# Three moves in the order of a two-block layer: gates of the first token tile head by head, the memory's norm eight pairs later, GpSimd's pooled means five pairs later

## The diff under test

Heads 2 to 5 of tile 0 each get a batch of gates of their own, where heads 2 and 3, and 4 and 5, shared one. This adds two batches: two exponentials on ScalarE and twelve small VectorE steps. The norm of the memory rows starts at pair 56, the key and value products at pair 64, where they stood at 48 and 56. GpSimd starts the pooled means of pass 0 when it issues pair 188, where it started them at 183; the attention on the other engines stays at 183 (`T["at"]`), and the last of the eight products that feed the means (`in2`) is read out by ScalarE at pair 182. Pass 1 (`s` = 1) isn't woven in.

```diff
-            batches_of = [((0, 1), (1, 2), (2, 4), (4, 6), (6, 8)), ((0, 2), (2, 4), (4, 8)), ((0, 4), (4, 8)), ((0, 4), (4, 8))][tt]
+            batches_of = [((0, 1), (1, 2), (2, 3), (3, 4), (4, 5), (5, 6), (6, 8)), ((0, 2), (2, 4), (4, 8)), ((0, 4), (4, 8)), ((0, 4), (4, 8))][tt]
...
-        T_NM, T_KV = 48, 56
+        T_NM, T_KV = 56, 64
+        ISSUED_AHEAD = 5
         T = {"n1": 131, "pg": 137, "e": 148, "f": 152, "n2": 156, "in2": 162, "at": 183, "o2": 218, "n3": 229, "mq": 235, "ma": 246,
              "mo": 257, "n4": 268}
...
         def mid_gpsimd(eng, s):
-            due = T["at"]
+            due = T["at"] + ISSUED_AHEAD
             steps_ = 0
             yield due
             if s == 0:
```

## The program it belongs to

```python
def peer(n, w_q, sub_keys, expert_u, expert_v):     # 8 heads, 128 keys, top 16
    ...
    vals, ci = lax.top_k(cand, TOPK)
    ...
    idx = (e1 * N_KEYS + e2).reshape(t, PEER_HEADS * TOPK)
    gates = jax.nn.softmax(vals.astype(jnp.float32), axis=-1)
    def block(args):
        xb, ib, gb = args
        ug = expert_u[ib]
        act = jax.nn.gelu(jnp.einsum("td,tkd->tk", xb, ug)) * gb
        vg = expert_v[ib]
        return jnp.einsum("tk,tkd->td", act, vg)

# in the second block
pooled = multiscale_pool(u)                         # trailing means minus the token
x = x + memory_cross_attention(rmsnorm_2(x, g_mem_q[l]), rmsnorm_2(mem, g_mem_kv[l]), ...)
```

## Baseline

| | before |
|---|---|
| median of 3 runs | 3129.66 us (3124.13 to 3129.86) |
| profiled execution | 3125.79 us, span 3123.5 us |
| gathers issued (L1751) | x512, the first at 193.5 us, the last at 1642.9 us |
| busy: TensorE, VectorE, ScalarE, GpSimd | 2523.4, 1384.0, 703.6, 707.0 us |
| GB/s, slices 9 to 12 of 40 (78 us each) | 421 421 422 419 |
| GB/s, slices 5, 7 and 17 | 356, 369, 369 |

### One profiled run, no edit

One profiled execution on the slowest core, in us unless ns is written; L12 is line 12 of the kernel. 1 busy time (PEld: TensorE's weight loads), 2 busy tenths in 40 slices (PEclk: granted clock), 3 DMA queues, 4 the chain that ended last, 5 costly groups with the idle time before them and its releaser, 6 DMA issues. The chain is left out here.

```text
span 3123.5 us, 33331 instructions
## 1 busy us (share of the span) xinstructions
PE 2523.4 (81%) x12787; PEld 1181.4 (38%) x12787; DVE 1384.0 (44%) x3094; ACT 703.6 (23%) x1957; POOL 707.0 (23%) x632
## 2 busy tenths in 40 slices
PE   8997795785556768567779978769999999999994
PEld 4453341341112324223337766623333333333331
DVE  3955675667778776565542152241111111111113
ACT  1232232322223232452232170101010100000001
POOL 0213333434444343644330011100000000000002
PEclk9998997996777889788899998989999999999997
DMA  5239999999999999999995363199999999999996
GB/s 190 108 131 414 356 407 369 409 421 421 422 419 410 421 405 411 369 420 421 421 421 202 136 203 91 70 386 404 417 404 413 411 410 412 407 420 406 407 411 261
DMA packets 151648, 1096.29 MB, mean 351 GB/s; under 512 B 17632, under 2 KB 24288, under 8 KB 53728
## 3 DMA queue, kind: packets, MB, share of 16 engines
q0 software_dynamic: 79232, 556.31, 43.8%
q1 hardware_dynamic: 63968, 526.82, 42.4%
q10 hardware_dynamic: 8288, 11.02, 1.0%
HBM read 1063.14 MB, written 30.93 MB: 350 GB/s over the span
## 5 line engine op out<-in xcount | busy, mean ns | idle before, releaser
L2063 PE MATMUL banks<-arena,spare 128*64 128x512 f32 x2048 | 626.5, 744 | 429.0 <-ACT spare L1970 423.4
L1881 DVE SCALAR_TENSOR_TENSOR arena<-arena 128x1024 f32<-128x1024 f32 x512 | 627.9, 1229 | 430.0 <-DMA arena<-in_expert_uv,picked 422.0
L1751 POOL DMA_INDIRECT arena<-in_expert_uv,picked x512 | 576.2, 1125 | 888.6 <-PE banks L2063 686.5
L2316 PE MATMUL banks<-arena,aT 128*64 128x512 f32 (+1 forms) x4032 | 614.5, 505 | 26.5 <-DMA arena<-in_expert_w 25.9
L2063 PEld LDWEIGHTS banks<-arena,spare 128*64 128x64 f32 x2048 | 146.4, 159 | 823.5 <-ACT spare L1970 590.4
L2316 PEld LDWEIGHTS banks<-arena,aT 128*64 128x64 f32 (+1 forms) x4032 | 212.5, 126 | 402.7 <-issue 354.9
L2640 DVE TENSOR_SCALAR aT<-banks 128x512 f32<-128x512 f32 (+1 forms) x49 | 30.2, 616 | 626.3 <-PE banks L2334 626.3
L2328 PE MATMUL banks<-arena,aT 128*64 128x512 f32 (+1 forms) x2016 | 304.0, 501 | 0.7 <-DMA arena<-in_expert_w 0.5
L2256 POOL DMA_INDIRECT picked<-moe_rows,extra x32 | 30.5, 955 | 1019.8 <-PE banks L2302 936.8
L1959 ACT ACTIVATE spare<-spare 128x2 f32<-128x2 f32 x256 | 52.0, 203 | 894.0 <-DVE arena L1881 884.3
L1141 PE MATMUL banks<-aT,arena 128*128 128x256 f32 x768 | 179.6, 392 | 1.6 <-DVE aT L1106 1.6
(11 more groups left out here) (318 smaller groups left out, 2164.3 us busy)
## 6 DMA issues: line engine op xcount, KB each, us to landing
arena<-in_expert_w SPq DMA_DIRECT2D x192, 2048.0 KB, 36.0
arena<-in_mid_w SPq DMA_DIRECT2D x58, 1024.0 KB, 4.8
arena<-in_w_q SPq DMA_DIRECT2D x8, 2048.0 KB, 27.6
expert_rows<-aT ACTq DMA_DIRECT2D x70, 128.0 KB, 9.2
arena<-in_expert_uv,picked POOLq DMA_INDIRECT x512
expert_rows<-h SPq DMA_DIRECT2D x8, 1024.0 KB, 14.9
arena<-in_w_in SPq DMA_DIRECT2D x3, 2048.0 KB, 14.7
arena<-in_w_out SPq DMA_DIRECT2D x2, 2048.0 KB, 7.8
```

The lines of the kernel that those rows point to most:

```text
L1751: eng.indirect_dma_start(places[place_of[n]], None, uv_rows, bass.IndirectOffsetOnAxis(ap=eidx[:, n:n + 1], axis=0))\
L1881: nc.vector.scalar_tensor_tensor(out=u, in0=u, scalar=1.0, in1=twice[tt % 2][:, n % 2, :], op0=ALU.mult, op1=ALU.mult, accum_out=dots[:, k ...
L2063: mm = nc.tensor.matmul(bank[g * HALF:(g + 1) * HALF, sum_bank[tt] + half, :], diag[:, (n + g) % NDIAG, :], places[place_of[n + g]][:, D + ...
L2316: mm = nc.tensor.matmul(bank[tile, b_, 0:width], xT[:, c % 2 * 4 + k, r0:r0 + nrows], w[:, k * D + lo:k * D + lo + width], start=c % 2 == ...
```

## Forecast, written ahead of the run

The gathers were taken to bound the kernel, at about 421 GB/s. Losses of 8.4 + 1.7, 4.5 and 6.2 + 1.4 us make 22.2 us, less 1 us for added work, giving 3108.5 us, 3101 to 3118 in 8 of 10 cases.

## Measured

Run time went down by 0.56%.

The changed kernel takes 3108.58 us (median of 5, 3107.94 to 3112.07); the kernel before, on the same chip, 3124.13 us (median of 5, 3122.37 to 3129.86). The ratio is 0.9944 with a 95% interval of 0.9934 to 0.9955, which is 17.5 us of 3124.13 (14 to 21 us); the two medians by themselves are 15.6 us apart. The profiled executions differ by 17.1 us in span (3123.5 to 3106.4).

The account below looks back on a forecast made before the run.

Parts of the forecast that it names:

- Gates: At head 2's gate in tile 0: ending ScalarE's 8.7 us wait regains 8.4 + 1.7 us of lost DMA time.
- Norm: At the memory rows' norm: ending ScalarE's 23.8 us wait regains only 4.5 us, most being filled with needed loads.
- Means: At GpSimd's pooled means of pass 0: ending its 15.7 us wait for ScalarE's copy regains 6.2 + 1.4 us.
- Carried to the end: Behind the last gather: everything waits for the gather stage to end, so it moves up by as much.

## Review

### Why the prediction was right, and where one of its terms was not

The main cause is shown: the change takes away three stalls of the gathers, and the time falls by what the DMA engines had lost in them, less what is lost again among the means. With only the gates of heads 2 to 5 made singly the kernel took 3118.54 us against 3128.1, with only the memory's norm eight pairs later 3123.99, with only GpSimd's means five pairs later 3123.18: 9.6, 4.1 and 4.9 us, 18.6 together, where the whole change gave 17.5 by its ratio (0.9944, 0.9934 to 0.9955) and 15.6 by its medians. The forecast was 21.2. The last gather starts at 1625.0 us instead of 1642.9.

- **Gates (priced at 10.1 us): held.** ScalarE waited 8.7 us for the gate of head 2, because one batch held it until head 3 had been searched. With single batches the loss between 320 and 360 us (the time that the DMA engines lose there against their full rate of 421 GB/s) went from 11.4 to 1.4 us.
- **Norm (priced at 4.5 us, not at the 23.8 us of ScalarE's wait): held.** With the norm alone the kernel was 4.1 us faster. For 20 us of the wait for the memory rows the DMA engines had moved 410 and 402 GB/s, bytes that had to be moved anyway; the largest loss was the 231 GB/s behind it. From 480 to 600 us the loss went from 9.9 to 3.8 us.
- **Means (priced at 7.6 us): the step that failed.** GpSimd had waited 15.7 us for a copy of ScalarE's before it began the pooled means, and issued no gather meanwhile. The prediction took the whole dry stretch of the DMA engines as gain and allowed 1 us for everything lost elsewhere, GpSimd's issuing among the means with it. The dry stretch did go (160 and 362 GB/s became 420 and 406), but from 1280 to 1320 us the rate was 340, 356, 408 and 360 GB/s, where it had been 427, 422, 388 and 368. From 1220 to 1400 us the loss went from 10.0 to 5.8 us: the term is 4.2 us. By the gathers' starts it is 2.9 us (a lead of 15.0 us ahead of the means, 17.9 at the end). In time the means alone gave 4.9 us, but with 3 to 9 us as the interval, so it is the profiles that tell 4 from 7.6.
- **Why the means give less: argued from the rows, not tested.** Behind the stall of before GpSimd found places free, and issued 24 gathers from 1265 to 1330 us without waiting for one. In the changed kernel it waits 15.9 us for TensorE to free places in the same stretch, so a delay of either engine there is no longer caught up. The later start also puts the means over the turn of tiles 2 and 3, where TensorE waits 5.6 us for the banks of the sum to be emptied; before, the means had ended ahead of it.
- **What gives these 3 us back is settled only in part.** Spread over twice as many pairs, the means left the loss as it was (6.3 us), so their density isn't it. Without the exponential and logarithm of the attention's softplus on ScalarE, and so without their table loads, it stayed (5.1 us). With the attention moved twelve pairs away, the means' stretch lost 2.4 us instead of 5.6, and the attention's 5.5 us (1320 to 1500 us). Means and attention each lose something by themselves; their shares where they overlap, and the cost of the turn, stay open. No single wait was found to explain it.
- **Carried to the end: held.** The last gather came 17.9 us earlier and the span was 17.1 us shorter.
- **The predicted 3108.5 us and the measured 3108.58 are closer than the reasoning was.** The prediction took 21.2 us from 3129.66 us, the median of three runs. With two more runs the median of the kernel before is 3124.13 us, 5.5 us lower, and the gain was 15.6 to 17.5 us, 3.7 to 5.6 us smaller than forecast: the mis-sized term and the lower time of before cancel. That the numbers agree so closely is luck.

### What to carry to other kernels

In a stage bound by transfers, price a wait by the time in which the DMA engines run dry, not by its length: here 8.7 us of ScalarE's waiting were worth 9.6 us, and 23.8 us were worth 4.1. When a stall is removed, look at what used to run right behind it with empty buffers, and will now run against the full stream; allow for a part of the gain being lost there (here a term of 7.6 us came to about 4). Work that an engine weaves between the transfers it issues has to be placed by that engine's own lead (GpSimd was four pairs ahead), or it waits for producers that haven't come to it yet.

### What the runs showed of the hardware

With gathers in flight a plain load is slow: the two loads of memory rows, 512 KB each, took 26.0 us (median) to land in the changed kernel, where between 480 and 600 us the gathers' queue filled 90.7% of the 16 engines' time and the loads' queue 10.0%. The loads of 1024 KB in that stretch took 39.0 us; the median of all 58 loads of the same tensor in that kernel is 9.0 us. These times count from the issue, so waiting behind other loads may be part of them. In the kernel before the memory rows took 22.4 us from an issue at 510.5 us, just as ScalarE came to need them, and it waited 23.8 us. "DMA: Bandwidth & Descriptors" of the Trainium skill, section "Queues, rings and completion order", says that each DMA engine takes turns between the queue rows that have work, a packet at a time, so a load beside gathers gets turns and not the engine; these shares agree with a load that shares the engines with the gathers, and no run here shows the single turns.
